# The last expert group's down projection split by column halves, with the embedding gate's products between the halves

**Profile.** The page is one execution under the profiler, slowest core; times in us unless marked ns, Lnnn a source line. Parts: engine busy times, 40 slices in busy tenths (PEclk is TensorE's granted clock), DMA queues, the critical chain, the costliest instruction groups (busy, mean ns, idle before and its releaser), DMA issues.

```text
span 680.1 us, 8403 instructions
## 1 busy us (share of the span) xinstructions
PE 625.0 (92%) x3536; PEld 423.9 (62%) x3536; DVE 227.2 (33%) x560; ACT 135.4 (20%) x347; POOL 9.6 (1%) x18
## 2 busy tenths in 40 slices
PE   7999999999999999999999999899884769876995
PEld 3688868855688888898888874554441314332344
DVE  2005345443396753545520111660111010101223
ACT  2114223223142215020120002210010001100234
POOL 1000000000000000100000000000000000000000
PEclk9999999999999999999999999999998988999999
DMA  9922363343302306306307959969999999999901
GB/s 350 429 85 86 124 218 155 123 188 124 124 17 108 124 0 248 124 1 245 126 1 291 430 236 424 430 278 422 427 426 424 429 419 430 425 425 422 422 40 62
DMA packets 16310, 167.70 MB, mean 247 GB/s; under 512 B 1808, under 2 KB 2320, under 8 KB 3728
## 3 DMA queue, kind: packets, MB, share of 16 engines
q1 hardware_dynamic: 16272, 167.15, 60.1%
HBM read 166.10 MB, written 1.05 MB: 246 GB/s over the span
## 4 chain that ended last, share of the span: by engine, by line
PE 81%; DMA 14%; DVE 2%; ACT 1%; issue 1%; SPq 0%; DVEq 0%; ACTq 0%
PE ps L601 78%; DMA s_work<-w_expert 6%; DMA s_wslot<-w_expert 6%; DMA s_wslot<-w_gz 2%; PE ps L699 1%; DVE s_work L2040 0%; PE ps L625 0%; ACT s_work L1317 0%; DVE s_work L2032 0%; PE ps L617 0%; ACT L1540 0%; ACT s_segments L1485 0%; ACT s_kv_win L1495 0%; DVE s_work L1631 0%; DVE s_work L1636 0%
## 5 line engine op out<-in xcount | busy, mean ns | idle before, releaser
L601 PE MATMUL ps<-s_aux,s_wslot 128*128 128x256 f32 (+1 forms) x1040 | 225.5, 380 | 0.6 <-ACT s_mid L1311 0.6
L601 PEld LDWEIGHTS ps<-s_aux,s_wslot 128*128 128x128 f32 (+1 forms) x1040 | 190.4, 188 | 29.8 <-issue 4.6
L601 PE MATMUL ps<-s_work 128*32 128x512 f32 (+10 forms) x296 | 68.7, 421 | 1.4 <-DVE s_work L1770 0.8
L601 PE MATMUL ps<-s_wslot,s_work 128*32 128x512 f32 (+1 forms) x304 | 63.4, 560 | 0.0
L601 PE MATMUL ps<-s_wslot,s_aux 128*128 128x512 f32 (+1 forms) x192 | 54.0, 435 | 2.5 <-DMA s_wslot<-w_gz 2.5
L2103 DVE TENSOR_TENSOR s_kv_win<-s_kv_win,ps 128x256 f32<-128x256 f32 x8 | 3.4, 420 | 149.8 <-ACT s_kv_win L1495 149.8
L601 PE MATMUL ps<-s_aux,s_work 128*32 128x512 f32 x80 | 38.5, 637 | 8.8 <-DMA s_work<-w_expert 8.8
L601 PE MATMUL ps<-s_mid,s_wslot 128*128 128x256 f32 x192 | 43.3, 380 | 0.0
L601 PEld LDWEIGHTS ps<-s_wslot,s_aux 128*128 128x128 f32 x192 | 28.8, 191 | 23.2 <-issue 23.0
L601 PE MATMUL ps<-s_mid,s_work 128*32 128x512 f32 x80 | 38.4, 637 | 4.7 <-DMA s_wslot<-w_expert 4.7
L601 PEld LDWEIGHTS ps<-s_mid,s_wslot 128*128 128x128 f32 x192 | 36.3, 190 | 6.5 <-issue 1.8
(11 more groups left out here) (354 smaller groups left out, 653.2 us busy)
## 6 DMA issues: line engine op xcount, KB each, us to landing
s_wslot<-w_expert SPq DMA_DIRECT2D x13, 2048.0 KB, 15.1
s_wslot<-w_expert SPq DMA_DIRECT2D x19, 1024.0 KB, 15.6
s_wslot<-w_g SPq DMA_DIRECT2D x8, 2048.0 KB, 8.4
s_wslot<-w_b SPq DMA_DIRECT2D x4, 2048.0 KB, 8.6
s_work<-w_expert SPq DMA_DIRECT2D x4, 2048.0 KB, 21.7
s_work<-w_expert SPq DMA_DIRECT2D x8, 1024.0 KB, 17.8
s_aux<-w_expert SPq DMA_DIRECT2D x4, 2048.0 KB, 18.7
s_mid<-w_expert SPq DMA_DIRECT2D x4, 2048.0 KB, 17.1
```

The source lines that it names most:

```text
L601: return pe.matmul(out, lhsT, rhs, start=start, stop=stop, skip_group_check=True)
```

**Old kernel.**

| | before |
|---|---|
| time, median of 3 runs (range) | 680.29 us (679.16 to 681.59) |
| the profiled execution, its own time | 681.98 us |
| its span | 680.1 us |
| PE busy | 625.0 us (92%) |
| DVE busy, ACT busy | 227.2 us (33%), 135.4 us (20%) |
| HBM read | 166.10 MB, 246 GB/s over the span |
| last expert's gate and up matrices, first half: issued, landed | 611.12, 625.67 us |
| last group: gate and up products | 625.72 to 634.53 us |
| granted TensorE clock in 611.00 to 625.70, 625.70 to 634.55, 636.40 to 673.30 us | 1.00, 0.81, 1.00 |
| DMA share in 625.70 to 642.10, 642.10 to 652.60, 652.60 to 673.30 us | 1.00 to 1.06, 0.53, 0.07 |

**Computes.**

```python
def rmsnorm(x, g):
    xf = x.astype(jnp.float32)
    y = xf * lax.rsqrt(jnp.mean(xf * xf, axis=-1, keepdims=True) + NORM_EPS)
    return (y * g.astype(jnp.float32)).astype(x.dtype)

def hier_moe(h, w_grp, w_exp, w_gate, w_up, w_down):
    # top-1 group of 4, then top-2 of its 8 experts; comb holds each token's weights
    ...
    for g in range(MOE_GROUPS):
        sl = slice(g * MOE_EXPERTS_PER_GROUP, (g + 1) * MOE_EXPERTS_PER_GROUP)
        a = jnp.einsum('td,edf->tef', ht, w_gate[sl])
        u = jnp.einsum('td,edf->tef', ht, w_up[sl])
        out = out + jnp.einsum('tef,efd,te->td', jax.nn.silu(a) * u, w_down[sl], comb[:, sl])
    return out.reshape(B, L, D)

# in the layer, D = 1024, expert width 256, embedding width 256
x = x + hier_moe(rmsnorm(x, g_ffn[i]), w_router_grp[i], w_router_exp[i],
                 w_exp_gate[i], w_exp_up[i], w_exp_down[i])
ple_gate = jax.nn.sigmoid(rmsnorm(x, g_ple[i]) @ w_ple_gate[i])
x = x + (p[i] @ w_ple_proj[i]) * ple_gate
return rmsnorm(x, g_final)
```

**Change tried.** The down matrices of the last group are loaded as column halves for all four experts, with half of the first gate matrix between them. The last group's down products are issued as two halves. Between them stand the scatter, the transposes and the gate's products for the first column half, which is half of the gate's contraction. The order of the pieces goes by column half first, then by token half. The gate's last two tiles are 384 and 128 columns wide instead of 256 and 256. The last squares move from ACT to DVE, and the loop over overflow experts stands ahead of the last group instead of behind it, with another place for its weights (its own lines are mostly left out here).

```diff
         pT_ple, w_ple = late[:, 0:512], late[:, 512:2560].rearrange("p (c n) -> p c n", c=2)
-        f_x = home(EXPERTS - 4)[:, 0:QT * D].rearrange("p (q d) -> p q d", q=QT)
+        pg_home_1 = home(EXPERTS - 5)
+        f_x, w_over = xnv, pg_home_1[:, 4096:6144]
         f_sil, f_act, sq_junk = late[:, 0:512], late[:, 512:1024], late[:, 1024:2048]
         plev = late[:, 2560:4608].rearrange("p (q d) -> p q d", q=QT)
...
@@ -474,7 +476,7 @@
 
 
         PLE_QUAD = 4
-        PLE_TILES = [(0, 0, 0, 512, 2), (0, 1, 0, 512, 3), (1, 0, 0, 512, 0), (1, 1, 0, 256, 1), (1, 1, 256, 256, 6)]
+        PLE_TILES = [(0, 0, 0, 512, 2), (1, 0, 0, 512, 0), (0, 1, 0, 512, 3), (1, 1, 0, 384, 1), (1, 1, 384, 128, 6)]
 
         block = ctx.enter_context(nc.Block())
...
@@ -567,19 +569,20 @@
             sp.wait_ge(gu_done, quad_ahead(31) + 1)
             load_half(31, 0, 2048, ld_gu[1])
             load_half(31, 2048, 2048, ld_gu_last)
-            for e in (28, 29):
-                load_down(e)
+            sp.wait_ge(down_done, quad_ahead(28) + 1)
+            load_half(28, 4096, 1024, ld_dn[1])
+            load_half(29, 4096, 1024, ld_dn[1])
             sp.wait_ge(down_done, quad_ahead(31) + 1)
             load_half(30, 4096, 1024, ld_dn[1])
             load_half(31, 4096, 1024, ld_dn[1])
-            load_half(30, 5120, 1024, ld_dn_last)
-            load_half(31, 5120, 1024, ld_dn_last)
-            for k in range(2):
-                sp.dma_start(pg_home[k][:, 0:4096], a[f"w_pg{k}"]).then_inc(ld_pg[k], 16)
+            sp.dma_start(pg_home[0][:, 0:2048], a["w_pg0"][:, 0:2048]).then_inc(ld_pg[0], 16)
+            for e in (28, 29, 30, 31):
+                load_half(e, 5120, 1024, ld_dn_last)
+            sp.dma_start(pg_home[0][:, 2048:4096], a["w_pg0"][:, 2048:4096]).then_inc(ld_pg_half, 16)
+            sp.dma_start(pg_home[1][:, 0:4096], a["w_pg1"]).then_inc(ld_pg[1], 16)
             sp.dma_start(gf, a["g_final"].partition_broadcast(P)).then_inc(ld_gf, 16)
 
 
-            sp.wait_ge(down_done, QUADS)
             sp.wait_ge(over_ready, 1)
...
 
             def x3_T(q, half):
 
-                pe.wait_ge(x3_half, 2 * q + half + 1)
+                pe.wait_ge(x3_half, 2 * half + q + 1)
                 for i in range(4):
                     c = 4 * half + i
                     last = pe.transpose(ps[:, 2 * (1 - q) + half, i * P:(i + 1) * P], xv[:, q, c * P:(c + 1) * P], ident)
...
 
-            def down(k):
-
-                pe.wait_ge(a_Tc, k + 1)
-                pe.wait_ge(ld_dn[k % 2], 64 * (k // 2 + 1))
+            def down(k, halves=(0, 1)):
+
                 if k < QUADS - 1:
                     pe.wait_ge(m_Gc, 2 * (k + 2))
+                if 0 in halves:
+                    pe.wait_ge(a_Tc, k + 1)
+                    pe.wait_ge(ld_dn[k % 2], 64 * (k // 2 + 1))
+                else:
+                    pe.wait_ge(ld_dn_last, 64)
                 w = [down_home(4 * k + i).rearrange("p (d j n) -> p d j n", d=2, j=2) for i in range(4)]
-                for dh in range(2):
-                    if dh and k == QUADS - 1:
-                        pe.wait_ge(ld_dn_last, 32)
+                for dh in halves:
                     for j in range(2):
                         for i in range(4):
                             r = slice(CAP * i, CAP * (i + 1))
                             last = mm(ps[r, 2 + dh, :], actT[:, j * P + CAP * i:j * P + CAP * (i + 1)],
                                       w[i][:, dh, j, :], j == 0, j == 1)
-                    if dh == 0 and k == QUADS - 1:
-                        last.then_inc(down_half, 1)
-                last.then_inc(down_done, 1)
+                last.then_inc(down_done if 1 in halves else down_half, 1)
 
             def ple_proj(q):
 
...
@@ -1189,13 +1192,10 @@
             n_over = pe.value_load(over[0:1, 15:16], min_val=0, max_val=MAX_OVER)
             scatter(QUADS - 2)
             scatter_matrix_last()
-            gate_up(QUADS - 1)
-            act_T(QUADS - 1)
-            down(QUADS - 1)
-
 
             with pe.If(n_over > 0):
-                pe.wait_ge(m_y, 2 * QUADS)
+                pe.wait_ge(m_STc, QUADS)
+                pe.wait_ge(m_Gc, 2 * QUADS)
                 for q in range(QT):
                     pe.wait_ge(f_rows, q + 1)
                     if q:
...
                     with pe.If(n_over > it):
+                        wv = w_over.rearrange("p (c b n) -> p c b n", b=2, c=KD // 2)
+                        for half in range(2):
+                            pe.wait_ge(ld_f, it * 48 + 16 * (half + 1))
+                            for b in range(2):
+                                for j in range(2):
...
@@ -1226,23 +1228,45 @@
                                               wv[:, dh, j, :], j == 0, j == 1)
                             last.then_inc(f_down, 1)
 
+            gate_up(QUADS - 1)
+            act_T(QUADS - 1)
+            down(QUADS - 1, (0,))
+
+
+            def ple_gate(k, chunks):
+
+                q, dh, o, n, bank = PLE_TILES[k]
+                w = w_ple_gate[dh]
+                for c in chunks:
+                    if dh == 0 and c == 0:
+                        pe.wait_ge(hT_done, 8 + q)
+                        pe.wait_ge(ld_pg[0], 16)
+                    if dh == 0 and c == 4:
+                        pe.wait_ge(hT_done, 8 + 2 + q)
+                        pe.wait_ge(ld_pg_half, 16)
+                    if dh == 1 and c == 0:
+                        pe.wait_ge(ld_pg[1], 16)
+                    last = mm(ps[:, bank, o:o + n], x3T[:, c, q * P:(q + 1) * P], w[:, c, o:o + n], c == 0, c == KD - 1)
+                if KD - 1 in chunks:
+                    last.then_inc(ple_g, 1)
+
             scatter_last(0, 0)
+            scatter_last(1, 0)
+            x3_T(0, 0)
+            x3_T(1, 0)
+            ple_gate(0, range(0, 4))
+            down(QUADS - 1, (1,))
+            ple_gate(1, range(0, 1))
             scatter_last(0, 1)
-            x3_T(0, 0)
-            scatter_last(1, 0)
+            scatter_last(1, 1)
+            ple_gate(1, range(1, 3))
             x3_T(0, 1)
-            scatter_last(1, 1)
-            for k, (q, dh, o, n, bank) in enumerate(PLE_TILES):
-                if k == 1:
-                    x3_T(1, 0)
-                    x3_T(1, 1)
-                pe.wait_ge(ld_pg[dh], 16)
-                w = w_ple_gate[dh]
-                for c in range(KD):
-                    if c % 4 == 0:
-                        pe.wait_ge(hT_done, 7 + 2 * q + 1 + c // 4)
-                    last = mm(ps[:, bank, o:o + n], x3T[:, c, q * P:(q + 1) * P], w[:, c, o:o + n], c == 0, c == KD - 1)
-                last.then_inc(ple_g, 1)
+            x3_T(1, 1)
+            ple_gate(1, range(3, 4))
+            ple_gate(0, range(4, KD))
+            ple_gate(1, range(4, KD))
+            for k in range(2, len(PLE_TILES)):
+                ple_gate(k, range(KD))
 
 
         @block.scalar
...
@@ -1475,8 +1499,6 @@
                 if k == QUADS - 1:
                     act.wait_ge(down_half, 1)
                     cp(ys_last[:, 0:512], ps[:, 2, :]).then_inc(m_y, 1)
-                    act.wait_ge(down_done, QUADS)
-                    cp(ys_last[:, 512:1024], ps[:, 3, :]).then_inc(m_y, 1)
                     return
                 act.wait_ge(down_done, k + 1)
                 if k == 0:
...
@@ -1502,6 +1524,11 @@
                 if k == QUADS - 1:
                     act.wait_ge(over_ready, 1)
                     n_over = act.value_load(over[0:1, 15:16], min_val=0, max_val=MAX_OVER)
+                    with act.If(n_over > 0):
+                        with act.Fori(0, MAX_OVER) as it:
+                            with act.If(n_over > it):
+                                act.wait_ge(f_gu, it * 2 + 2)
+                                A(f_sil, ps[:, 2, :], ACT.Silu).then_inc(f_silu, 1)
                 silu(k)
                 act_T_copy(k)
                 outputs(k)
...
-                    with act.If(n_over > it):
-                        act.wait_ge(f_gu, it + 1)
-                        A(f_sil, ps[:, 2, :], ACT.Silu).then_inc(f_silu, 1)
-
-
-            for k in range(4):
+            for k, (q, dh) in enumerate(((0, 0), (1, 0), (0, 1), (1, 1))):
+                if k == 2:
+                    act.wait_ge(down_done, QUADS)
+                    cp(ys_last[:, 512:1024], ps[:, 3, :]).then_inc(m_y, 1)
                 act.wait_ge(x3_half, k + 1)
-                c = slice(k * 512, (k + 1) * 512)
-                A(sq_junk[:, (k % 2) * 512:(k % 2 + 1) * 512], x[:, c], ACT.Square, scale=2.0 * D ** -0.5,
-                  accum_out=ssq3[:, k:k + 1]).then_inc(ssq_done, 1)
-                if k < 3:
-                    act.wait_ge(ssq_done, 6 + k + 1)
-                if k % 2:
-                    q = k // 2
-                    act.wait_ge(ssq_done, 6 + k + 1)
-                    act.wait_ge(sum_done, 2 + q + 1)
```

(155 more changed lines are left out.)

2 lines of the change are left out of this document (removed).

**Effect.** The edit hardly moved the run time (+0.18%).

| | before | after |
|---|---|---|
| time, median of 22 runs | 680.49 us | 681.64 us |
| ratio to before, 95% interval | | 1.0018 (1.0011 to 1.0026) |
| span of the profiled execution | 680.1 us | 679.7 us |
| last group's down products begin | 636.41 us | 634.25 us |
| last tanh begins | 673.29 us | 672.80 us |

The kernel became slower by 0.18%, 1.15 us between the medians. The profiled execution after has the shorter span all the same. Its last down products begin 2.16 us earlier, and so does the landing that the last group waits for: in both kernels they begin 10.74 us after the last expert's first gate and up load has landed (at 625.67 us before, 623.51 after). That landing moves with the whole stream of weights; the start lies anywhere from 633.5 to 636.5 us in the traces of this study, in kernels with either order.

What follows compares the result with a forecast made beforehand. The prediction took TensorE to set the end from the last group's down products on: +1.2 us idle and +0.3 us narrow tile make +1.5 us, less some tenths for the removed wait and branch, so 681.6 us, range 679.8 to 683.2.

Steps and rivals of the forecast that it cites:

- no clear change: Whole kernel: time within 0.3% of before, chance 0.63; faster by over 0.3% 0.09, slower by over 0.3% 0.28.
- The stretch is TensorE's and has about 0.5 us idle to win: From 636.41 us to the first gate weight load at 644.60: TensorE sets the end, about 0.5 of 8.19 us idle.
- The new order idles 1.7 us: TensorE around the split down halves: 0.9 us for the first copy, 0.8 us for additions and a copy; plus 1.2 us.
- The narrow tile of 128 columns adds 0.3 us: Gate's last tile on TensorE: its 128-column width costs an estimated 0.3 us.
- 1.5 forecast: Sum of the forecast's two losses on TensorE: +1.2 us idle and +0.3 us narrow tile.
- Nothing is won behind TensorE: From last tanh to square root, 2.48 us: squares leaving ACT win at most 0.5 us, table delay and late DVE counter.
- The table pair of the first token half's root: ACT before a 5.1 us tile: 0.29 + 1.28 + 1.28 us delay the next tanh by about 1 us.
- The squares' move: Squares leaving ACT behind TensorE: worth at most 0.5 us of 2.48 us from last tanh to square root.
- The removed wait and the branch give back some tenths: Removed wait and branch: some tenths of a us taken off the +1.5 us sum.

**Why the prediction was right.**

The prediction said 681.6 us and no clear change; the kernels' medians are 681.64 against 680.49 us, 0.18% slower. The forecast lay 1.3 us above the 680.29 us known then, and 1.15 us were measured. The main cause is idle time of TensorE, which set the time from the last group's down products on. In single executions the stretch from the first of these products to the last output issue grew from 40.63 to 42.32 us, by 1.69 us. Two thirds of it, 1.14 us, come from the work put between the two down halves. The new order puts behind the first half only work that needs that half's copy out of PSUM, so TensorE stands still for 0.95 us where a change of weights alone takes 0.11, and the extra changes of weights around the second half take 0.30 us. In three kernels with the halves one behind the other again, and the rest of the products in the new order, the stretch was 41.17 to 41.18 us when the wait for a late load that they met is taken off. The 0.55 us that these kernels still lose against before are the other waits of the new order, for the two additions and the transposed tile's copy. The kernel before with nothing changed but the halves split, a scatter between them, took 42.04 us for the stretch; there the copies of both halves were waited for.

- *The stretch is TensorE's and has about 0.5 us idle to win.* Held. TensorE was idle for some 0.5 of the 8.19 us ahead of the first gate weight load. Filling such gaps could not have brought more.
- *The new order idles 1.7 us.* Held: 0.95 for the copy, 0.16 and 0.42 for the additions, 0.16 for the transposed tile's copy, 1.69 us in all. That is 1.2 more than before. That it equals the growth of the stretch is chance.
- *The narrow tile of 128 columns adds 0.3 us.* This step failed. With the tiles back at 256 and 256 columns the last tanh began 38.51 us after the first down product instead of 38.55: it costs 0.04 us.
- *Not in the prediction: changing between products of 32-column weights and of full ones.* The split adds one change each way. TensorE loaded the second down half's weights 0.19 us after the gate products ahead of it were through, and the next full weights 0.11 us after the half: 0.3 us in all. It stood in for the narrow tile, so the sum came out by luck (1.67 us more to the last tanh, against 1.5 forecast) with one term wrong and one missing. The Trainium skill, "TensorEngine Tiling (Array Packing)", section "Key Properties", says that a change of the tiling mode drains TensorE; the two short pauses agree with that, and no run here isolates them.
- *Nothing is won behind TensorE.* Held: 3.77 us from the last tanh to the last output issue, 3.75 before. The table pair of the first token half's root now holds up the fourth tile's tanh, from about 671.0 to 671.73 us, and without it the stretch was 0.71 us shorter (the prediction said about 1 us for the delay). DVE came late with its squares, as forecast: the last root waited 0.61 us for them. The squares' move was put at 0.5 us at most; with them back on ACT the stretch was 43.32 us, 1.0 us longer, since the fourth tile's square then delays the last tanh too. These two numbers belong to the new order and don't add up to the difference from before.
- *The removed wait and the branch give back some tenths.* Only 0.10 us of it can be seen. The wait for the second half's load is gone (0.10 us before). Of the branch nothing could be seen: TensorE's pause where it stood was 0.11 us, the same as between the adjacent halves and the scatter with the branch moved away.

The stretches and the timed ratios of all kernels, with before at 40.63 us:

| kernel | stretch, us | of it, wait for the second half's load | time against before |
|---|---|---|---|
| after | 42.32 | 0 | +0.11 to +0.26% |
| after, halves adjacent | 42.64 | 1.46 | +0.13 to +0.32% |
| the same, loads of before | 41.90 | 0.72 | +0.19 to +0.40% |
| the same, gate loads held | 41.86 | 0.69 | +0.07 to +0.32% |
| after, without the table pair | 41.61 | 0 | +0.01 to +0.24% |
| after, tiles of 256 and 256 | 42.21 | 0 | +0.24 to +0.51% |
| after, squares on ACT | 43.32 | 0 | +0.32 to +0.58% |
| before, loads split | 40.46 | 0 | -0.17 to +0.06% |
| before, products split | 42.04 | 0 | -0.04 to +0.22% |

The gap is shown by stretches of single executions, one for each kernel. In them the gap behind the first half is 0.94 to 0.95 us in every kernel that has it, and the three adjacent kernels agree within 0.01 us once the load is taken off. The timed ratios, with an uncertainty of 0.5 us and more, agree with the stretches except for the even tiles, but don't show it by themselves: none of the adjacent kernels was timed faster than the kernel after. They pay for the late load, in two of them also ahead of the stretch (0.17 and 0.6 us). No kernel was timed in which the halves were adjacent and the load on time, so that the full 1.1 us could be had back is worked out, not run.

**What to carry to other kernels.**

Where one engine sets the time and is busy all but half a microsecond of eight, an order that promises to hide waits can win that half microsecond and no more. Count what stands ready behind each piece that is split: two halves in a row hide the copy of the first behind the second, while a half followed by its own consumers exposes the copy in full. One gate product of 0.86 us behind the second half was enough to hide that half's copy; transposes of 0.44 us were not. And look at how long the tile behind a table change runs: 2.9 us of root and tables fit behind a tile of 6.9 us, and no longer behind one of 5.2 us (384 of 512 columns), as a tanh, its product with the embedding and a square come first.

**What else the runs showed.**

**The last load comes late in the kernels of the new form.** Counted from the landing of the last expert's first gate and up load, the last down half came after 12.5 us in the kernel before and in the one with the products split, and after 12.7 in the kernel before with the loads split. With the halves adjacent it came after 13.8, 13.9 and 13.75 us, though the bytes ahead of it in the queue were the same. Neither the form of the loads nor the gate's loads behind it explain that. What goes along with it is an instruction fetch of TensorE's or another engine's program. The DMA queues of the adjacent kernel with the loads of before, from 620 to 624 us, and of the kernel before with split loads, from 640 to 644 us (packets, MB, share of 16 engines):

```profile
q1 hardware_dynamic: 213, 1.62, 97.6%
q8 instruction: 1, 0.02, 1.7%
```

```profile
q1 hardware_dynamic: 126, 1.65, 97.6%
q8 instruction: 1, 0.02, 1.7%
```

1.7% of 16 engines for 4 us is 1.1 us of one DMA engine. All ten kernels have two such fetches between 612 and 650 us. In the kernels of the old form the second falls behind 640 us, after the last down half has landed; in those of the new form, where the code of the overflow experts is jumped over earlier, both fall between 618 and 634 us, among the loads. The extra delay is 1.1 to 1.4 us, about one fetch. This is an inference from times that go together; no run moved the branch alone. And one fact speaks against a plain delay of one DMA engine, which would hold up every load behind it. In the adjacent kernel with the loads of before only the last expert's two down halves were late (they landed after 11.4 and 13.9 us, before the change after 10.0 and 12.5). The other expert's second half, queued between them, landed after 11.0 us against 10.9. So the cause of the late load stays open. The Trainium skill, "Runtime: NRT & Kernel Launch", section "Instruction fetch mechanics", says that an engine fetches its program by its own DMA queue in blocks of 16 KiB, and that a taken branch out of the loaded blocks forces such a fetch; the packets of 0.02 MB agree with the size.

The kernel after doesn't wait for the late load: its last down half landed at about 640.1 us, and TensorE was ready for it only at 643.75. The work between the halves hides the load as it was meant to, at the price of the gap.

**A change of table cost its 1.28 us and hardly more.** From the start of the root's table load at 668.83 to the end of the load back at 671.71 us is 2.88 us: two loads of 1.28, a root of 0.29 and 0.03 us between. The Trainium skill, "ScalarE: Activation LUTs", section "What ACT_TABLE_LOAD costs", gives 1283 ns for the load, which the rows show, and a drain of 1380 ns with each, which they don't; here the measurement decides.
